# A transformer layer in fp32 on one core: second modulation summed off TensorE, MoE accumulators that start from x

### Which function is being tuned?

```python
mod = (jax.nn.silu(c) @ w_mod[l] + b_mod[l])[:, None, :]
sh1, sc1, g1, sh2, sc2, g2 = jnp.split(mod, 6, axis=-1)
h = modulate(rmsnorm(x, norm1[l]), sh1, sc1)
...
x = x + g1 * (jnp.concatenate([y_gla, y_ssd], axis=-1) @ w_out[l])
h2 = modulate(rmsnorm(x, norm2[l]), sh2, sc2).reshape(Bsz * L, D)
f_lat = moe_ffn(h2, w_router[l], b_router[l], w_gate_up[l], b_gate_up[l], w_down[l], b_down[l])
x = x + g2 * f_lat.reshape(Bsz, L, D)
return rmsnorm(x, final_norm)
```

### What does the change do?

The second modulation leaves TensorE's weight path. Its units are now 256 columns by all 1024 rows. VectorE multiplies and adds the first four units itself; for the other twelve ScalarE multiplies each of a unit's eight row blocks in place by its value of `silu(c)`, GpSimd adds the eight blocks in three halving steps, and TensorE only adds the 128 partitions with a matmul of ones, four units at a time. Two of the accumulators lie where the convolution's last two chunks go, so these chunks wait. `g2` is multiplied into each job's down result as it is copied out of bank 2; `b_down` is no longer added in each job but once, as gates times scaled `b_down`, after 32 jobs. Banks 4 to 7 start from x, so the end squares and scales the banks directly, and the store is cut in four.

```diff
+        g1b, sh2b, w2b = (gB[:, 1024 * i:1024 * (i + 1)] for i in range(3))
+        g2x = gB[:, 3072:3584]
+        down_bias = gB[:, 4096:4608]
...
+                return (S["mod2v_used"], i + 1) if i < 4 else (S["mod2_used"], i - 3)
...
+        mod2_acc = [conv[:, 6:8, :].rearrange("p m t -> p (m t)"), sS.rearrange("p d c -> p (d c)")]
+
+        def mod2_unit(i):
+            w = front_slot(U_MOD2[i]).rearrange("p (k c) -> p k c", k=KC)
+            return w, mod2_acc[i // 4 % 2][:, 256 * (i % 4):256 * (i % 4) + 256]
...
-                    r, k = divmod(i, KC)
-                    src = A["w_mod"][k * P:(k + 1) * P, (r + 1) * UNIT:(r + 2) * UNIT]
+                    b, col = i // 4, 512 * (i % 4)
+                    col += UNIT * (b // 2 + 1) + 256 * (b % 2)
+                    src = A["w_mod"][:, col:col + 256].rearrange("(k p) c -> p k c", p=P)
+                    dst = dst.rearrange("p (k c) -> p k c", k=KC)
...
-            for t in range(NT):
-                sp.wait_ge(S["out_ready"], t + 1)
-                sp.dma_start(out[0, t * P:(t + 1) * P, :], x_tm[:, t, :]).then_inc(S["stored"], 16)
-            sp.wait_ge(S["stored"], 16 * NT)
+            for r in range(4):
+                t, half = divmod(r, 2)
+                cols = slice(512 * half, 512 * half + 512)
+                sp.wait_ge(S["out_ready"], r + 1)
+                sp.dma_start(out[0, t * P:(t + 1) * P, cols], x_tm[:, t, cols]).then_inc(S["stored"], 16)
+            sp.wait_ge(S["stored"], 64)
...
+            for i in range(4, N_MOD2):
+                if i in (8, 12):
+                    pool.wait_ge(S["mod2_summed"], i // 4 - 1)
+                pool.wait_ge(S["mod2_scaled"], i - 3)
+                w, acc = mod2_unit(i)
+                step(nc.gpsimd.tensor_tensor(w[:, 0:4, :], w[:, 0:4, :], w[:, 4:8, :], ALU.add))
+                step.settle()
+                step(nc.gpsimd.tensor_tensor(w[:, 0:2, :], w[:, 0:2, :], w[:, 2:4, :], ALU.add))
+                step.settle()
+                nc.gpsimd.tensor_tensor(acc, w[:, 0, :], w[:, 1, :], ALU.add).then_inc(S["mod2_used"], 1)
...
-            for c in range(3):
-                pool.wait_ge(S["bias_in"], 16 * PARTS * (2 if c < 2 else 3))
+            for c in range(2):
+                pool.wait_ge(S["bias_in"], 16 * PARTS * 2)
...
-            for i, dst in enumerate((g1b, sh2b, w2b, g2b)):
-                src = mod2_rows.rearrange("r g c -> (r g c)")[1024 * i:1024 * (i + 1)]
-                pool.dma_start(dst, src.partition_broadcast(P)).then_inc(S["rows2_in"], 16)
+            rows2 = mod2_rows.rearrange("r g c -> (r g c)")
+            for i, dst in enumerate((g1b, sh2b, w2b)):
+                pool.dma_start(dst, rows2[1024 * i:1024 * (i + 1)].partition_broadcast(P)).then_inc(S["rows2_in"], 16)
+            for half in range(2):
+                pool.dma_start(g2x[64 * half:64 * half + 64, :], rows2[3072 + 512 * half:3584 + 512 * half].partition_broadcast(64)
+                               ).then_inc(S["rows2_in"], 16)
...
-            pool.dma_start(down_bias, bias_rows[:, 2 * FF:2 * FF + D]).then_inc(S["bias_split"], 16)
+            for half in range(2):
+                pool.dma_start(down_bias[64 * half:64 * half + NE, :], A["b_moe"][:, 2 * FF + 512 * half:2 * FF + 512 * half + 512]
+                               ).then_inc(S["down_in"], 16)
...
+            def mod2_scale(i):
+                await_unit(sc, U_MOD2[i])
+                w, _ = mod2_unit(i)
+                for k in range(KC):
+                    last = A_(w[:, k, :], w[:, k, :], ACT.Copy, scale=cs[:, k, 0:1])
+                last.then_inc(S["mod2_scaled"], 1)
+
+            sc.wait_ge(S["cs_ready"], 1)
             for i in range(5, len(FM)):
                 fm_evac(i)
-                if i >= 5:
-                    conv_silu(i - 5)
+                if i < 11:
+                    mod2_scale(2 * i - 6)
+                    mod2_scale(2 * i - 5)
+                if i >= 7:
+                    conv_silu(i - 7)
+            conv_silu(6)
+            conv_silu(7)
...
-                sc.wait_ge(S["fsq"], r + 1)
+                sc.wait_ge(S["moe_done"], r + 1)
                 cols = slice(512 * half, 512 * half + 512)
-                A_(h2[:, t, cols], x_tm[:, t, cols], ACT.Square, accum_out=stat[:, 24 + t + 4 * half:25 + t + 4 * half]
+                A_(h2[:, t, cols], bank[4 + r], ACT.Square, accum_out=stat[:, 24 + t + 4 * half:25 + t + 4 * half]
                    ).then_inc(S["fst"], 1)
             for t in range(NT):
-                sc.wait_ge(S["fsq"], 2 * NT + t + 1)
+                sc.wait_ge(S["fsq"], t + 1)
...
-            def mod_unit(u, dst, k, used):
-
-                await_unit(pe, u)
-                w = front_slot(u)
-                for g in range(4):
-                    last = mm(dst[32 * g:32 * g + 32, :], cs[:, k, :], w[:, 512 * g:512 * (g + 1)],
-                              start=(k == 0), stop=(k == KC - 1))
-                last.then_inc(used, 1)
...
+            def mod2_sum(b):
+
+                pe.wait_ge(*((S["mod2_used"], 4 * b) if b else (S["mod2v_used"], 4)))
+                if b % 2 == 0:
+                    pe.wait_ge(*((S["fm_evac"], 5) if b else (S["row1_ready"], 2)))
+                for g in range(4):
+                    last = mm(bank[b // 2][32 * g:32 * g + 32, 256 * (b % 2):256 * (b % 2) + 256], ones[:, 0:32],
+                              mod2_acc[b % 2][:, 256 * g:256 * g + 256], start=True, stop=True)
+                last.then_inc(S["mod2_summed"], 1)
...
-                mod2_units(4 * (a - 2), 4)
                 fm_part(2 * a + 1, 0, KC)
                 fm_part(2 * a + 2, 0, KC)
+                if a < 5:
+                    mod2_sum(a - 2)
...
+            mod2_sum(3)
...
+            def gates_turn():
+
+                pe.wait_ge(S["gates_ready"], 2)
+                for half in range(2):
+                    for t in range(2):
+                        last = mm(bank[4][64 * half:64 * half + NE, t * P:(t + 1) * P], GT[:, t, 0:NE], ident, start=True, stop=True)
+                last.then_inc(S["gates_T"], 1)
+
             gather_first(0)
             gather_second()
+            gates_turn()
             gather_turn(0)
-            def scatter(jobs, first=False, final=False):
-
-                pe.wait_ge(S["y_ready"], jobs + 1)
-                pe.wait_ge(S["sgt_ready"], jobs + 1)
+            def accumulate_rows():
+
+                pe.wait_ge(S["xnew_ready"], 4)
+                pe.wait_ge(S["ranks_read"], 1)
+                pe.wait_ge(S["gates_T_read"], 1)
+                for t in range(2):
+                    for half in range(2):
+                        last = mm(acc(t, half), ident, x_tm[:, t, 512 * half:512 * half + 512], start=True, stop=False,
+                                  skip_group_check=True)
+                return last
+
+            def accumulate_down_bias():
+
+                pe.wait_ge(S["down_scaled"], 2)
+                for t in range(2):
+                    for half in range(2):
+                        rows = slice(64 * half, 64 * half + NE)
+                        mm(acc(t, half), GTT[rows, t, :], down_bias[rows, :], start=False, stop=False, skip_group_check=True)
...
+            def scatter(jobs, final=False):
+
+                pe.wait_ge(S["y_ready"], jobs)
+                pe.wait_ge(S["sgt_ready"], jobs)
                 for t in range(2):
                     for half in range(2):
                         rows = slice(64 * half, 64 * half + 64)
-                        last = mm(acc(t, half), SGT[rows, t, :], ysb[rows, :], start=first, stop=final,
+                        last = mm(acc(t, half), SGT[rows, t, :], ysb[rows, :], start=False, stop=final,
                                   skip_group_check=True)
                         if final:
                             last.then_inc(S["moe_done"], 1)
...
-                scatter(j, first).then_inc(S["scat_done"], 1)
+                last = accumulate_rows() if first else scatter(j)
+                last.then_inc(S["scat_done"], 1)
...
-                pe.wait_ge(S["sgt_ready"], j + 2)
-                for half in range(2):
-                    last = mm(bank[2][64 * half:64 * half + 64, :], job_sel,
-                              down_bias[:, 512 * half:512 * half + 512], start=True, stop=False)
-                last.then_inc(S["sel_used"], 1)
+                pe.wait_ge(S["sgt_ready"], j + 1)
...
+            accumulate_down_bias()
...
+            for i in range(4):
+                await_unit(v, U_MOD2[i])
+                w, acc = mod2_unit(i)
+                step(TS(acc, w[:, 0, :], cs[:, 0, 0:1], None, ALU.mult))
+                for k in range(1, KC):
+                    step.settle()
+                    last = STT(out=acc, in0=w[:, k, :], scalar=cs[:, k, 0:1], in1=acc, op0=ALU.mult, op1=ALU.add)
+                    if k < KC - 1:
+                        step(last)
+                last.then_inc(S["mod2v_used"], 1)
+
```

(79 more changed lines are left out.)

### What did one profiled run look like?

The page is one execution under the profiler, slowest core; times in us unless marked ns, Lnnn a source line. Parts: engine busy times, 40 slices in busy tenths (PEclk is TensorE's granted clock), DMA queues, the critical chain, the costliest instruction groups (busy, mean ns, idle before and its releaser), DMA issues.

```text
span 1287.8 us, 15440 instructions
## 1 busy us (share of the span) xinstructions
PE 1215.7 (94%) x5884; PEld 504.9 (39%) x5885; DVE 399.6 (31%) x853; ACT 153.2 (12%) x266; POOL 54.4 (4%) x87
## 2 busy tenths in 40 slices
PE   4999999898999999999999999999999999999995
PEld 2434788754333333333333333333333333333332
DVE  3178331737323222232222222222222223222224
ACT  2131211542001000010000000100000001000001
POOL 4000450100000000000000000000000000000000
PEclk8989999999999999999999999999999999999999
DMA  9588522433999689999999999999996999999993
GB/s 320 220 326 331 218 95 76 157 117 136 415 430 428 286 333 429 428 429 427 430 429 428 429 429 428 430 427 429 429 428 275 397 430 429 428 429 428 428 429 154
DMA packets 43288, 455.36 MB, mean 354 GB/s; under 512 B 5832, under 2 KB 7944, under 8 KB 15104
## 3 DMA queue, kind: packets, MB, share of 16 engines
q1 hardware_dynamic: 40400, 447.77, 83.0%
q0 software_dynamic: 2864, 7.27, 1.8%
HBM read 453.36 MB, written 1.65 MB: 353 GB/s over the span
## 4 chain that ended last, share of the span: by engine, by line
PE 60%; DMA 35%; DVE 3%; SPq 1%; issue 1%; ACT 1%; DVEq 0%; ACTq 0%
DMA ring<-in_w_gate_up 33%; PE bank L1233 23%; PE bank L1264 9%; PE bank L845 6%; PE bank L899 5%; PE bank L1182 3%; PE bank L1212 3%; PE bank L1102 2%; DMA ring<-in_w_mod 1%; PE bank L767 1%; PE bank L1198 1%; PE bank L1247 1%; PE bank L1087 1%; PE bank L1144 1%; PE bank L1010 1%
## 5 line engine op out<-in xcount | busy, mean ns | idle before, releaser
L1233 PE MATMUL bank<-ring,fB 128*64 128x512 f32 x2176 | 480.0, 594 | 30.0 <-DMA ring<-in_w_gate_up 29.2
L1233 PEld LDWEIGHTS bank<-ring,fB 128*64 128x64 f32 x2176 | 152.9, 137 | 337.1 <-issue 267.7
L1264 PE MATMUL bank<-ring,modrow 128*64 128x512 f32 x1088 | 246.7, 595 | 0.0
L1727 DVE TENSOR_SCALAR fB<-bank 128x512 f32<-128x512 f32 x34 | 23.5, 692 | 425.7 <-PE bank L1233 425.7
L1264 PEld LDWEIGHTS bank<-ring,modrow 128*64 128x64 f32 x1088 | 75.1, 136 | 133.9 <-issue 116.6
L727 ACT ACTIVATE sS<-fB 128x512 f32<-128x512 f32 x34 | 21.4, 631 | 890.1 <-DVE fB L1727 890.1
L1182 PE MATMUL bank<-cB,fB 128*64 128x512 f32 x280 | 75.3, 617 | 1.0 <-DVE fB L1698 1.0
L845 PE MATMUL bank<-hA,ring 128*128 128x512 f32 (+1 forms) x192 | 70.8, 525 | 0.0
L1212 PE MATMUL bank<-modrow,fB 64*128 64x512 f32 x280 | 69.6, 615 | 0.8 <-DVE modrow L1747 0.8
L899 PE MATMUL bank<-ring,hA 128*128 128x256 f32 x256 | 59.6, 394 | 0.1
L1717 DVE COPY fB<-bank 128x512 f32<-128x512 f32 x35 | 24.2, 692 | 101.5 <-PE bank L1198 101.5
(11 more groups left out here) (328 smaller groups left out, 821.0 us busy)
## 6 DMA issues: line engine op xcount, KB each, us to landing
ring<-in_w_gate_up SPq DMA_DIRECT2D x128, 2048.0 KB, 21.6
ring<-in_w_down SPq DMA_DIRECT2D x64, 2048.0 KB, 20.4
ring<-in_w_mod SPq DMA_DIRECT2D x24, 1024.0 KB, 12.4
ring<-in_w_in SPq DMA_DIRECT2D x12, 1024.0 KB, 9.3
ring<-in_w_out SPq DMA_DIRECT2D x4, 1024.0 KB, 8.8
gB<-mod_rows POOLq DMA_DIRECT2D x4, 512.0 KB, 5.8
cB<-in_b_moe POOLq DMA_DIRECT2D x9, 128.0 KB, 2.8
hA<-in_xT SPq DMA_DIRECT2D x1, 1024.0 KB, 6.6
```

The source lines that it names most:

```text
L1233: last = mm(b[64 * half:64 * half + 64, :], xg[:, k, :], w[:, col + 512 * half:col + 512 * half + 512], start=(first and k == 0), stop=(k ...
L1264: last = mm(bank[2][64 * half:64 * half + 64, :], actT[:, q, 64 * hh:64 * hh + 64], pair(GPAIR + hh)[:, q * 1024 + 512 * half:q * 1024 + 5 ...
```

### How fast was the old version?

| what | value |
|---|---|
| median of three runs | 1284.73 us (1283.54 to 1285.14) |
| the profiled execution, its time / its span | 1289.65 us / 1287.8 us |
| TensorE matmul busy | 1215.7 us (94%) |
| VectorE / ScalarE / GpSimd busy | 399.6 us / 153.2 us / 54.4 us |
| mean granted TensorE clock | 0.986 |
| read from HBM | 453.36 MB |

### Did it help?

The edit cost 2.0% of the run time.

| | before | changed |
|---|---|---|
| median | 1284.93 us | 1312.2 us (1309.73 to 1313.94) |
| ratio, 95% interval | | 1.0203 (1.0186 to 1.0219) |
| span of the profiled execution | 1287.8 us | 1307.8 us |
| first weight matmul of the expert stream | 316.68 us | 340.43 us |
| from there to the last scatter | 958.8 us | 959.2 us |

A forecast was written before the change was run, and what follows sets the result against it. The prediction took TensorE's chain of waits from about 79 us and the expert stream from about 345 us as the bound; savings of 6 + 3 + 0.5 = 9.5 us gave 1275.2 us, predicted as 1275.5 us, range 1269 to 1282.

The forecast's parts named there:

- the price of GpSimd's adds: Second modulation in the front: GpSimd needs 2.1 us for 1024 columns; VectorE's convolution was charged nothing for these adds.
- TensorE's four modulation turns of 16.6 us: Front, TensorE's chain: one turn of 5.91 us and three of 3.57 us go; 6 us counted as saved of 14.6.
- ScalarE's scalings take 0.4 us: Front: 96 scalings of 256 columns, sixteen between an item's copies; six items about 7.5 us each from 88 us, near 132.
- GpSimd needs about 4 us a unit: Front, adds of the second modulation: about 4 us a unit, ending near 139 us; sums hold TensorE once or twice.
- The end saves 3 us: After the last scatter: VectorE's multiply and add of four banks go, squares and scalings read banks; about 3 us saved.
- The expert stream saves 0.5 us: Bias matmuls, 0.2 us a job, hide behind transfers except in two repeated experts and first job; with bias turn, 0.5 us.
- The strongest way to the other side: Front: scalings at 0.59 us, GpSimd slowed beside VectorE, items 10.5 us, front 10 us later; 1291 us; slower given 0.06.

### Why was the prediction wrong?

The main cause: while GpSimd works on SBUF, VectorE's operations on SBUF wait for the whole of the add that is running, and the two take turns, one instruction each. In the change 36 adds run back to back from 89 to 146 us, just over the depthwise convolution. Its 0.42 us operations take 0.8, 1.3 or 2.4 us, a chunk 17 us instead of 5, and the last chunk is ready near 159 us instead of 123. With the adds taken to TensorE and ScalarE's scalings kept, the kernel took 1292.8 us instead of 1312.2: 19.5 us. In that kernel TensorE's own waits for GpSimd's sums (8.9 and 2.5 us) are gone as well, but two other runs point at VectorE: with adds that nobody reads or waits for, put into a kernel without them, it took 14.9 us more; and with the change's adds cut into pieces of 256 columns it took 10.8 us less, though TensorE's waits for GpSimd grew to 14.0 and 6.3 us.

The step of the prediction that failed is the price of GpSimd's adds: it counted the time that GpSimd needs, and put what they do to VectorE at nothing.

- *TensorE's four modulation turns of 16.6 us leave the chain, and the front ends earlier by 6 us.* Wrong in the result: the front ended 23.8 us later, and took 28.3 us more when both traces are counted from VectorE's first copy of the first modulation, ahead of the change. That the turns leave TensorE is true. The chain left TensorE too: it went over to VectorE's convolution, which the prediction's sum did not price under load. VectorE was 19 of every 20 us busy from 80 to 120 us before, which was the warning: it had no slack to be held in.
- *ScalarE's scalings take 0.4 us and pace the items to about 132 us.* Right: 6.48 us for sixteen. Without the GpSimd adds ScalarE was done with the last of the items at 130.8 us. But no run shows the 6 us that the prediction kept of TensorE's turns: with the adds on TensorE and the fourth sum moved ahead the kernel took 1283.3 us, and with the modulation wholly back on TensorE 1282.4. Scalings that nobody reads, on top of the latter, cost 5.4 us. How much of the 6 us the change's own short sums would have kept stays open, as in the former three of TensorE's sums take 3.66 us instead of 0.64 to 1.08.
- *GpSimd needs about 4 us a unit and ends near 139 us; its sums hold TensorE once or twice.* Near: 4.7 us a unit, ended at 146 us, TensorE held for 8.9 and 2.5 us. The size of GpSimd's own work was no surprise; that nothing else was charged for it is the step that failed, 19.5 us.
- *The order of the fourth partition sum* (TensorE's matmul of ones over the last four units) was not priced at all. It stands behind three items in TensorE's queue, VectorE's next work stands behind its row, and TensorE then waits for VectorE. With GpSimd out of the way this cost 9.5 us (1292.8 against 1283.3 us), part of it because TensorE idles and its granted clock drops: 0.94 and 0.83 from 120 to 150 and from 150 to 180 us with the sum behind the items, 1.00 and 0.89 with it ahead. In the change itself the stretch from 120 to 150 us has 0.82 where before it was 1.00. The levels are 1.2 and 2.4 GHz, and the drop follows idle time: the same small matmuls took 0.57 us after TensorE had waited 4.29 us, and 0.37 us after a wait of 0.38 us.
- *The end saves 3 us.* Right, slightly small: 12.3 us became 8.2, and this half of the change alone made the kernel 4.0 us faster, 1282.4 us.
- *The expert stream saves 0.5 us.* Not seen: 958.8 us before, 959.2 after, a difference too small to judge. The 2 MB transfers set most of it, and taking the down-bias matmuls out of the jobs shortened nothing that shows.
- *The strongest way to the other side*, an item of 10.5 us from ScalarE and a GpSimd slowed beside VectorE, at 1291 us, had the pair of engines right and the victim wrong: it is VectorE that pays most, and 1291 us was 21 short.

In sum, by ratios times 1285 us: 19.5 us for GpSimd's adds, 9.5 for the place of the fourth sum, 1 for what ScalarE's pace leaves over TensorE's gain, less 4 for the end, is 26 us, and 1.0203 is 26 us. That it adds up proves nothing, as each part is the difference to the next kernel. A check of its own is in the traces: from VectorE's first copy of the first modulation to the first weight matmul of the expert stream the three parts in the front are 18.2, 8.1 and 2.0 us, 28.3 in all. The steps were undone one after the other, and in another order they might share the sum differently, as the 14.9 us of the adds that nobody reads show.

The trace of the kernel before already held the evidence. GpSimd's operations from 174 us on, and VectorE's (timelines):

```profile
175.61 2.12 POOL L483 TENSOR_TENSOR cB<-cB,pB 64x1024 f32<-64x1024 f32 x1
177.79 1.03 POOL L487 CAST pB<-cB 64x1024 bf16<-64x1024 f32 x1
178.90 2.11 POOL L483 TENSOR_TENSOR cB<-cB,pB 32x1024 f32<-32x1024 f32 x1
```

```profile
176.20 0.56 DVE L1474 TENSOR_TENSOR pB<-bank,mask 128x384 f32<-128x384 f32 x1 [14.70 <-PE bank L978]
...
178.98 2.13 DVE L1445 TENSOR_SCALAR gB<-gB 128x128 f32<-128x128 f32 x1
181.03 0.24 DVE L1447 TENSOR_SCALAR qv<-gB 128x64 f32<-128x64 f32 x1
...
182.33 0.34 DVE L1445 TENSOR_SCALAR gB<-gB 128x256 f32<-128x256 f32 x1
```

A VectorE operation on 128 columns, begun just after the add at 178.90, took 2.13 us and ended as the add ended; on 256 columns, at 182.33 us with GpSimd's adds and casts over, it took 0.34 us. The one whose input comes from a bank ran through the add of 175.61 in its usual 0.56 us. The Trainium skill, page "SBUF — State Buffer", section "SBUF: two separate sides", describes this as a port pair that the two engines share under an exclusive lock, held for the whole instruction, and not as a split of bandwidth. The trace agrees, with 761 ns beside short adds and 1486 ns beside long ones. Which ports are involved no run here shows.

### What carries over to other kernels?

Before work goes to GpSimd, look at what VectorE does in the same microseconds: if it works from SBUF to SBUF and has no slack, each of its operations may take as long as the GpSimd instruction beside it, as here, and VectorE's stretch is then the count of its operations times that. The kernel loses the part that is waited for: here the convolution ended at 159 us with the adds and at 129 without, and the kernel took 19.5 us more. If the work must stay on GpSimd, cut it into short instructions (10.8 us here), or put it where VectorE reads banks or idles, which no run tried. When an engine is relieved, follow the chain to the next engine and walk its queue in order: what stands behind a wait matters as much as what takes the time.

### What did the runs show of the hardware?

- VectorE and GpSimd took turns by whole instructions on SBUF data. Operations with two inputs (1486 ns instead of 416 for 128x189), scans (1272 ns instead of 670) and operations with one input and per-partition scalars (1533 ns instead of 542 for 128x512) were held. The one checked with an input from a bank (0.56 us) was not, and neither were four operations on one column each: they took their usual 0.34 us together at 95.02 us, inside an add that ran from 94.40 to 97.15 us.
- GpSimd paid less, about the length of one VectorE operation for each add: 1024 columns took it 2.51 us in the change, and 2.12 us in the kernel before, where an add on fewer partitions met little of VectorE's work; a VectorE operation alone takes 0.42 us. That the add's extra 0.39 us is a wait for that one operation is likely, but not shown.
- Rows of 1 KB instead of 8 KB for the modulation's weights raised the packets of that queue from 40,400 to 55,024. No run changed this alone; the kernel with the adds on TensorE and the fourth sum ahead reads these rows and is within 0.1% of the one that reads the long ones (ratios 0.9977 and 0.9969), so a cost, if there is one, is small or made up for elsewhere.
